# Softmax layer of a hybrid decoder step: GpSimd's scaling by 1/sum as a product of two tensors, the second one column repeated along the row

## Chip, cores and metric

One core of one Trainium2 chip runs the whole program. The metric is the device time of one execution in microseconds (us), lower is better. Engines are named as in the profile: PE is TensorE, DVE is VectorE, ACT is ScalarE, POOL is GpSimd, SP is SyncE.

## What is computed

The program is one inference step of a two-layer decoder trunk for a prompt of 1024 positions (model width 1024, 16 heads of 64, 4 heads of keys and values) and for 8 sample sequences with one new token each and 2048 past positions in pages of 128. Layer 0 uses stick-breaking attention, layer 1 forgetting attention (FoX), whose weights are a softmax. Each layer is followed by an output projection and a convolutional feed-forward part. What the change touches is the softmax of layer 1:

```python
decay = cum[..., pos][..., None] - cum[..., None, :]
visible = key_pos[None, :] <= pos[:, None]
p = jax.nn.softmax(jnp.where(visible, z + decay, -jnp.inf), axis=-1)
o = jnp.einsum('bngqs,bsnd->bqngd', p.astype(v.dtype), v)
```

All of it is in f32.

## The kernel before

The function `attention(l, first)` is built twice, for l = 0 and l = 1; `fox` is true for l = 1 and chooses the softmax form. The prompt's attention is cut into 128 steps N: 16 heads of 8 steps, one for each block of 128 query rows. The blocks of a head come in the order 0, 7, 1, 6, 2, 5, 3, 4 (`ORDER`), and a block i works on L = (i + 1) * 128 keys, so that the L of the steps of a head are 128, 1024, 256, 896, 384, 768, 512, 640. An odd step of the numbering is thus always a long one (1024, 896, 768, 640). A prompt row tile is 128 partitions by L values; four such buffers (`rows`) are used in turn.

A step of layer 1 goes through the engines in this order:

- PE, `scores(N)` (L1583, L1588): products of queries and keys into PSUM, and the causal mask. Issued three steps ahead.
- DVE, `read_scores(N)` (L1798, L1801): adds the decay and takes the row maximum, writes `rows` and the negated maximum into the `stat` tile.
- ACT, `mid(N)` (L1983): the exponential in place, with its row sum into `stat`.
- DVE, `invert(N)` (L1806): the reciprocal of the sum into column 3 of `stat`.
- POOL (L2095): multiplies the row tile by that column, in place, and releases `s_w`.
- PE, `turn(N)` (L1605): transposes the tile block by block, in groups of four blocks, into PSUM.
- ACT and DVE in turn, `copy_turned(N)` (L2007, L1815): copy the groups to SBUF.
- PE, `values(p)` (L1620), once for every two steps: products with V. ACT (L2013) and DVE (L1821, L1823) bring the sum out.

The order of the work on each engine is written out by hand, as one loop over N per engine, each engine with its own sequence and in order. The parts that matter here: on DVE, a step is `invert(N + 1)`, `read_scores(N + 2)`, `copy_turned(N)`, and at some steps `low_queries` or `low_keys`, then `store_o`. On ACT, a step is the copy of the right half of an output, `copy_turned(N)`, then `mid(N + 2)`. On PE, a step is `turn(N)`, `scores(N + 3)`, every second time `values`, then pieces of the sample sequences' work. POOL does the scaling of step N and, once for a head, the rounding of the next queries (L2086), and at four steps that of keys (L2082).

Once for each head from the third on, DVE's `low_queries` (L1767) subtracts the rounded queries from the queries: two inputs in SBUF, 64 partitions by 1024. It stands in DVE's step N where N is a multiple of 8, that is behind `invert(N + 1)` for the head's step of 1024 keys. There are 14 of them in the layer (heads 1 to 14 have one beside their step of 1024 keys, heads 0 and 15 have none). `low_keys` (L1761) is the same for keys, four times.

```python
def low_queries(h):
    dve.wait_ge(s_qhi, h + 1 - first.HEADS)
    nc.vector.tensor_tensor(queries[h % 2][half(h + 1), :], qT[half(h), h // 2, 0:SEQ],
                            queries[h % 2][half(h), :].bitcast(F32), ALU.subtract).then_inc(s_q, 1)
```

Beside the prompt's steps runs the work of the sample sequences: in the first half of the layer PE turns and scores the key pages (L1631, L1648, L1657, "key part" below), then DVE sums log-forget values and reduces the samples' softmax (L1846, L1852, L1867, L1878, L1883), and in the last 49 steps PE multiplies with the value pages (L1695, L1706, "value part").

Of the kernel before, what the change touches and what calls it, by code (L numbers as in the profile page):

```python
# [17 lines left out]
ALU = mybir.AluOpType  # L18
ACT = mybir.ActivationFunctionType
AX = mybir.AxisListType  # L20
P = 128
# [9 lines left out]
def trunk_program(nc, x_prompt, x_sample, cache_k, cache_v, cache_logf, state_conv, page_table,  # L31
# [26 lines left out]
    with ctx:  # L58
# [78 lines left out]
        def sem(name):  # L137
            guard = nc.semaphore(name)
            mine.append((guard, guard.__enter__()))
            return mine[-1][1]  # L140
# [424 lines left out]
        def half(h):  # L565

            return slice((h % 2) * HALF, (h % 2 + 1) * HALF)
# [800 lines left out]
        ROWS = 4  # L1368
# [14 lines left out]
        def attention(l, first):  # L1383
# [8 lines left out]
            def tile(name, shape, dt=F32, end=W + WBYTES):  # L1392
                n = 4
                for x in shape[1:]:
                    n *= x
                t = at(f"{name}_{l}", shape, off[0], dt)
                off[0] += n + (-n % 32)
                assert off[0] <= end, name
                return t

            ident_q, mask_q = tile("ident_q", [P, P], F32R), tile("mask_q", [P, P], F32R)
            rows = [tile(f"rows{j}", [P, SEQ]) for j in range(ROWS)]
# [4 lines left out]
            stat = tile("stat", [P, 4, 4])  # L1407
# [28 lines left out]
            s_z, s_mid, s_read, s_w = (sem(f"at_{n}_{l}") for n in ("scores", "mid", "scores_read", "weights"))  # L1436
# [59 lines left out]
            def keys_of(N):  # L1496
                return (block_of(N) + 1) * P

            def two_banks(N):
                return not fox and block_of(N) >= 4  # L1500

            def uppers(N):
                return sum(1 for M in range(N + 1) if two_banks(M))
# [20 lines left out]
            def queries_at(N):  # L1524

                h = (N + 3) // ST + 1
                return [h] if (N + 3) % ST == 1 and 2 <= h < NH else []

            def keys_at(N):

                return [(h // HG + 1, j) for j in range(2) for h in queries_at(N - 1 - j)
                        if h % HG == 1 and h // HG >= 1 and h // HG + 1 < NKV]

            with phase() as block:
# [542 lines left out]
                @block.gpsimd  # L2077
                def _(pool):
                    def high_keys(g, j):
                        pool.wait_ge(s_z, HG * ST * (g - 1))  # L2080
                        side = (g, 1 - g)[j]
                        nc.gpsimd.tensor_copy(k_hi[half(side), g % 2, :], kvT[half(g), g // 2, 0:SEQ]).then_inc(s_khi, 1)  # L2082

                    def high_queries(h):
                        pool.wait_ge(s_z, ST * (h - 1))
                        nc.gpsimd.tensor_copy(queries[h % 2][half(h), :], qT[half(h), h // 2, 0:SEQ]).then_inc(s_qhi, 1)  # L2086

                    if not fox:
                        nc.gpsimd.memset(skip[:, P:SEQ], 0.0).then_inc(s_once, 1)
                    nc.gpsimd.memset(qd[:, :, :, :], 0.0).then_inc(s_qd, 1)  # L2090
                    for N in range(STEPS):
                        L = keys_of(N)
                        if fox:
                            pool.wait_ge(s_rc, N + 1)
                            nc.gpsimd.tensor_scalar(rows[N % ROWS][:, 0:L], rows[N % ROWS][:, 0:L], stat[:, N % 4, 3:4], None,  # L2095
                                                    ALU.mult).then_inc(s_w, 1)
                        else:
                            if N == 0:
                                pool.wait_ge(s_once, ONCE)
                            pool.wait_ge(s_sig, N + 1)  # L2100
                            nc.gpsimd.tensor_tensor(rows[N % ROWS][:, L - P:L], rows[N % ROWS][:, L - P:L], tri_strict[:, :],
                                                    ALU.mult).then_inc(s_diag, 1)
                            pool.wait_ge(s_diag, N + 1)
                            c1 = L
                            if two_banks(N):
                                c1 = 512
                                pool.wait_ge(s_read_up, uppers(N))
                                nc.gpsimd.tensor_tensor(rows[N % ROWS][:, c1:L], rows[N % ROWS][:, c1:L],
                                                        keep[N % PB][:, SEQ - L + c1 + 1:SEQ + 1], ALU.mult).then_inc(s_w_up, 1)
                            pool.wait_ge(s_read, N + 1)  # L2110
                            nc.gpsimd.tensor_tensor(rows[N % ROWS][:, 0:c1], rows[N % ROWS][:, 0:c1],
                                                    keep[N % PB][:, SEQ - L + 1:SEQ - L + c1 + 1], ALU.mult).then_inc(s_w, 1)
                        for h in queries_at(N):
                            pool.wait_ge(s_w, N + 1)
                            high_queries(h)
                            pool.wait_ge(s_qhi, h + 1 - first.HEADS)
                        for g, j in keys_at(N):
                            pool.wait_ge(s_w, N + 1)
                            high_keys(g, j)
                            pool.wait_ge(s_khi, 2 * (g - first.GROUPS) + 1 + j)  # L2120
                    out.slab.low(pool, 0)
# [49 lines left out]
```

## Time and profile before

| | |
|---|---|
| median of 3 runs | 2832.91 us (2830.50 to 2833.17) |
| the profiled execution, its time | 2832.23 us |
| its span in the profile | 2830.5 us |
| PE busy | 2698.7 us, 95% |
| DVE busy | 1396.8 us, 49% |
| ACT busy | 938.3 us, 33% |
| POOL busy | 1012.4 us, 36% |
| prompt attention of layer 1 on POOL (L2095) | 1576.2 to 1957.5 us from the span's start |

Rows of groups read: line, engine, operation, output <- inputs, shapes, count, then busy us and mean ns of one, then the engine's idle time before them and what ended it. Timeline rows read: start in us from the span's start, duration in us, engine, line, operation, shapes, count, and in brackets the idle time before it and who ended it. An "x2" with one shape joins two instructions of different shape that ran back to back. Rows of waits read: who waited, for whom, us in total, times, the longest. PE is the matmul, PEld its weight load.

### The profile page before, as it was taken

What the parts mean: (1) busy time and instruction counts of PE and PEld (TensorE: products, weight loads), DVE (VectorE), ACT (ScalarE), POOL (GpSimd) and SP (SyncE); (2) the same over time, 40 slices, a digit from 0 to 9 for tenths busy, and PEclk for the clock granted to TensorE, in tenths of its full rate; (3) what the DMA queues carried; (4) which work ended last, traced back from release to release, by engine and by line L of the source; (5) the groups of instructions that cost most, each with busy time, mean ns of one, the idle gap of its engine ahead of it and who ended that gap; (6) DMA issues with size and microseconds to landing.
All of it is one profiled execution on the core that took longest, in us unless ns stands there. A gap on an engine that the chain in (4) does not pass through costs nothing. (4 is left out here: it accounts for less than half of the span.)

```text
span 2830.5 us, 49710 instructions
## 1 busy us (share of the span) xinstructions
PE 2698.7 (95%) x18940; PEld 2516.8 (89%) x18940; DVE 1396.8 (49%) x2105; ACT 938.3 (33%) x1553; POOL 1012.4 (36%) x647
## 2 busy tenths in 40 slices
PE   8989978899999999999999999787999999999998
PEld 7977756699999999999999777566999999999998
DVE  3168878744333333333552566776443333333345
ACT  4148866622111112111321476354222111111112
POOL 2136657612222222222221466575122222222221
PEclk9999989899999999999999999899999999999999
DMA  4123214311111111111111443243111111111111
GB/s 154 49 66 103 86 35 118 104 60 45 45 45 45 51 53 45 45 45 51 44 49 38 121 128 90 70 140 106 60 45 45 45 45 48 56 45 45 45 45 68
DMA packets 176338, 185.31 MB, mean 65 GB/s; under 512 B 30326, under 2 KB 165967, under 8 KB 175860
## 3 DMA queue, kind: packets, MB, share of 16 engines
q1 hardware_dynamic: 173580, 172.66, 19.8%
q10 hardware_dynamic: 2448, 9.44, 1.0%
q8 instruction: 98, 1.61, 0.2%
q0 software_dynamic: 144, 1.05, 0.1%
q14 instruction: 68, 0.56, 0.1%
HBM read 173.24 MB, written 10.04 MB: 65 GB/s over the span
## 5 line engine op out<-in xcount | busy, mean ns | idle before, releaser
L484 PE MATMUL psum<-x_hi,w_hi 128*128 128x344 f32 x2688 | 576.5, 323 | 9.8 <-POOL w_lo L535 7.3
L484 PE MATMUL psum<-x_lo,w_hi 128*128 128x344 f32 x2688 | 570.3, 320 | 0.0
L484 PE MATMUL psum<-x_hi,w_lo 128*128 128x344 f32 x2688 | 568.0, 320 | 0.0
L484 PEld LDWEIGHTS psum<-x_hi,w_hi 128*128 128x128 f32 x2688 | 450.1, 188 | 12.2 <-issue 9.4
L484 PEld LDWEIGHTS psum<-x_lo,w_hi 128*128 128x128 f32 x2688 | 454.7, 189 | 0.0
L484 PEld LDWEIGHTS psum<-x_hi,w_lo 128*128 128x128 f32 x2688 | 448.5, 188 | 0.0
L1128 POOL TENSOR_TENSOR act_lo<-gate,act_hi 128x1032 fp32r<-128x1032 f32 x44 | 106.4, 2417 | 702.0 <-ACT act_hi L1086 702.0
L938 POOL TENSOR_TENSOR w_lo<-raw,w_hi 128x2048 fp32r<-128x2048 f32 x44 | 203.5, 4625 | 421.2 <-ACT w_hi L934 421.2
L1141 DVE TENSOR_TENSOR xT<-psum,xT 128x1032 f32<-128x1032 f32 x168 | 206.9, 1232 | 261.6 <-PE psum L484 257.4
L2095 POOL TENSOR_SCALAR rows<-rows,stat 128x128 f32<-128x128 f32 (+7 forms) x128 | 219.8, 1727 | 147.3 <-DVE stat L1806 146.7
L1149 DVE TENSOR_TENSOR a_pad<-psum,rstd 128x1032 f32<-128x1032 f32 x44 | 54.2, 1233 | 384.4 <-PE psum L484 384.4
L1605 PEld LDWEIGHTS psum<-ident,rows 128*128 128x128 f32 x1152 | 129.8, 144 | 117.5 <-issue 62.0
L1605 PE MATMUL psum<-ident,rows 128*128 128x128 f32 x1152 | 188.6, 289 | 42.8 <-POOL rows L2095 28.4
L934 ACT ACTIVATE w_hi<-raw 128x2048 fp32r<-128x2048 f32 x44 | 84.3, 1916 | 417.5 <-DMA raw<-in_ffn_w_b_dram 210.8
L1084 ACT ACTIVATE conv<-conv 128x1032 f32<-128x1032 f32 x44 | 46.9, 1066 | 518.6 <-DVE conv L1172 518.6
L484 PE MATMUL psum<-act_hi,down_hi 128*128 128x344 f32 x996 | 211.0, 320 | 0.9 <-DVE xT L1141 0.9
L484 PE MATMUL psum<-act_hi,down_lo 128*128 128x344 f32 x996 | 211.6, 321 | 0.0
L484 PE MATMUL psum<-act_lo,down_hi 128*128 128x344 f32 x996 | 209.5, 318 | 0.0
L1620 PE MATMUL psum<-wt,tokv 128*64 128x128 f32 x2304 | 174.2, 286 | 8.3 <-DVE oT L1821 7.9
L1620 PEld LDWEIGHTS psum<-wt,tokv 128*64 128x64 f32 x2304 | 143.2, 142 | 41.0 <-issue 28.1
L1583 PE MATMUL psum<-k_hi,queries 128*128 128x512 f32 (+3 forms) x384 | 157.9, 414 | 12.9 <-DVE keep L1787 5.9
L484 PEld LDWEIGHTS psum<-act_hi,down_hi 128*128 128x128 f32 x996 | 166.1, 188 | 4.1 <-issue 2.8
(259 smaller groups left out, 4237.1 us busy)
## 6 DMA issues: line engine op xcount, KB each, us to landing
kpage<-in_cache_k_dram SPq DMA_DIRECT2D x256, 128.0 KB, 2.0
vpage<-in_cache_v_dram SPq DMA_DIRECT2D x256, 128.0 KB, 2.0
raw<-in_ffn_w_a_dram SPq DMA_DIRECT2D x22, 1024.0 KB, 5.2
raw<-in_ffn_w_b_dram SPq DMA_DIRECT2D x22, 1024.0 KB, 5.2
raw<-in_ffn_w_down_dram SPq DMA_DIRECT2D x22, 1024.0 KB, 4.9
raw<-in_w_qkv_dram SPq DMA_DIRECT2D x10, 1024.0 KB, 5.2
ncum<-ncum_scratch ACTq DMA_DIRECT2D x16, 512.0 KB, 4.0
raw<-in_w_o_dram SPq DMA_DIRECT2D x6, 1024.0 KB, 5.0
```

Of the source, the lines that this page charges most:

```text
L484: last = nc.tensor.matmul(out[:, c, 0:NG], w[:, k, cols], r(k)[:, c * NG:(c + 1) * NG], start=(k == 0 and part == 0), stop=(k == kt - 1 an ...
L934: nc.scalar.activation(dst, src, ACT.Copy).then_inc(self.s_hi, 1)
L938: nc.gpsimd.tensor_tensor(dst, src, hi.bitcast(F32), ALU.subtract).then_inc(self.s_lo, 1)
L1084: nc.scalar.activation(conv[m][:, :], conv[m][:, :], ACT.Gelu_apprx_tanh).then_inc(s_gelu, 1)
L1128: nc.gpsimd.tensor_tensor(act_lo[:, m, :], gate[m][:, :], act_hi[:, m, :].bitcast(F32), ALU.subtract).then_inc(s_alo, 1)
L1141: nc.vector.tensor_tensor(thirds(xT[:, t, :]), acc[side][:, :, 0:NG], thirds(xT[:, t, :]), ALU.add).then_inc(s_added, 1)
L1149: nc.vector.tensor_tensor(thirds(a_pad[m][:, 2:2 + TOK]), acc[0][:, :, 0:NG], thirds(rstd[:, :]), ALU.mult).then_inc(s_acopy, 1)
L1583: last = nc.tensor.matmul(out[:, c0:c1], q, keys[:, h // HG % 2, c0:c1], start=(keys is k_hi), stop=(keys is k_lo))
L1605: last = nc.tensor.transpose(t_ps[g % TB][:, (j - j0) * P:(j - j0 + 1) * P], rows[N % ROWS][:, j * P:(j + 1) * P], ident[:, :])
L1620: last = nc.tensor.matmul(o_ps[p % 2][m % 2][:, e * P:(e + 1) * P], tokv[:, j, kv], wt[p % 2][:, wt_columns(2 * p + e, j, j + 1)], start=( ...
L2095: nc.gpsimd.tensor_scalar(rows[N % ROWS][:, 0:L], rows[N % ROWS][:, 0:L], stat[:, N % 4, 3:4], None, ALU.mult).then_inc(s_w, 1)
```

## The change

In layer 1, POOL's multiplication of a row tile by the reciprocal of its sum is written as `tensor_tensor` with the column `stat[:, N % 4, 3:4]` repeated along the row as second tensor, in place of `tensor_scalar` with that column as its scalar operand. Output, first input, wait and release are unchanged, and so is all of layer 0.

```diff
                         if fox:
                             pool.wait_ge(s_rc, N + 1)
-                            nc.gpsimd.tensor_scalar(rows[N % ROWS][:, 0:L], rows[N % ROWS][:, 0:L], stat[:, N % 4, 3:4], None,
-                                                    ALU.mult).then_inc(s_w, 1)
+                            nc.gpsimd.tensor_tensor(rows[N % ROWS][:, 0:L], rows[N % ROWS][:, 0:L],
+                                                    stat[:, N % 4, 3:4].broadcast_to([P, L]), ALU.mult).then_inc(s_w, 1)
```

## Rows read from the trace of the kernel before

**Rows 1.** The page's busy times, and one piece of the chain that ended last.

```profile
PE 2698.7 (95%) x18940; PEld 2516.8 (89%) x18940; DVE 1396.8 (49%) x2105; ACT 938.3 (33%) x1553; POOL 1012.4 (36%) x647
...
1966.52 98.59 PE psum L484 x612
```

**Rows 2.** Waits of PE: key part 1602 to 1760, then 1760 to 1958.

```profile
PE psum L1605 <- POOL rows L2095: 2.3, 6, 0.4
...
PE psum L1605 <- POOL rows L2095: 23.2, 23, 3.8
...
PE psum L1695 <- DMA vpage<-in_cache_v_dram: 2.9, 5, 0.7
```

**Rows 3.** Busy time by head (start:end, length, PE, PEld, DVE, ACT, POOL, clock, DMA, GB/s).

```profile
1626.34:1650.13 23.79, 22.79 (x223) 17.92 (x223) 15.19 (x53) 16.73 (x40) 14.75 (x10) 1.00 0.47 126
...
1770.53:1802.12 31.59, 25.31 (x159) 17.97 (x158) 26.76 (x56) 11.16 (x26) 14.84 (x9) 0.89 0.27 80
...
1850.85:1871.63 20.78, 18.35 (x187) 14.40 (x187) 15.23 (x47) 10.65 (x26) 14.75 (x9) 1.00 0.51 143
```

**Rows 4.** Timeline of one head in the value part, POOL, PE, ACT.

```profile
1850.85 3.75 POOL L2095 TENSOR_SCALAR rows<-rows,stat 128x1024 f32<-128x1024 f32 x2 [2.24 <-DVE stat L1806]
...
1853.74 1.09 PE L1605 MATMUL psum<-ident,rows 128*128 128x128 f32 x8 [1.66 <-POOL rows L2095]
...
1854.94 0.60 ACT L2007 ACTIVATE wt<-psum 128x512 f32<-128x512 f32 x1 [2.43 <-PE psum L1605]
1855.43 1.03 ACT L1983 ACTIVATE rows<-rows,stat 128x896 f32<-128x896 f32 x1
...
1856.85 3.75 POOL L2095 TENSOR_SCALAR rows<-rows,stat 128x896 f32<-128x896 f32 x2 [2.25 <-DVE stat L1806]
...
1859.43 0.98 PE L1605 MATMUL psum<-ident,rows 128*128 128x128 f32 x7 [0.27 <-POOL rows L2095]
...
1864.24 0.87 PE L1605 MATMUL psum<-ident,rows 128*128 128x128 f32 x6 [0.43 <-POOL rows L2095]
```

**Rows 5.** Groups by form: the scaling on POOL, its four long forms.

```profile
L2095 POOL TENSOR_SCALAR rows<-rows,stat 128x1024 f32<-128x1024 f32 x16 | 45.5, 2846 | 49.9 <-DVE stat L1806 49.9
L2095 POOL TENSOR_SCALAR rows<-rows,stat 128x896 f32<-128x896 f32 x16 | 40.4, 2527 | 39.8 <-DVE stat L1806 39.8
L2095 POOL TENSOR_SCALAR rows<-rows,stat 128x768 f32<-128x768 f32 x16 | 35.3, 2207 | 28.9 <-DVE stat L1806 28.9
L2095 POOL TENSOR_SCALAR rows<-rows,stat 128x640 f32<-128x640 f32 x16 | 30.2, 1887 | 12.1 <-DVE stat L1806 11.8
```

**Rows 6.** Groups by form: products and a difference of two tensors on POOL.

```profile
L2111 POOL TENSOR_TENSOR rows<-rows,keep 128x512 f32<-128x512 f32 x80 | 87.5, 1094 | 37.1 <-DVE keep L1787 36.7
...
L2108 POOL TENSOR_TENSOR rows<-rows,keep 128x128 f32<-128x128 f32 x16 | 6.6, 413 | 1.8 <-DVE keep L1782 0.6
...
L938 POOL TENSOR_TENSOR w_lo<-raw,w_hi 128x2048 fp32r<-128x2048 f32 x44 | 203.5, 4625 | 421.2 <-ACT w_hi L934 421.2
```

**Rows 7.** Timeline in layer 0: a POOL product, and DVE's query difference begun inside it.

```profile
368.15 1.10 POOL L2111 TENSOR_TENSOR rows<-rows,keep 128x512 f32<-128x512 f32 x1
368.30 2.03 DVE L1767 TENSOR_TENSOR queries<-qT,queries 64x1024 fp32r<-64x1024 f32 x1
...
518.85 1.22 DVE L1767 TENSOR_TENSOR queries<-qT,queries 64x1024 fp32r<-64x1024 f32 x1
```

**Rows 8.** Timeline in layer 1: the same DVE operation inside POOL's scaling.

```profile
1626.34 3.75 POOL L2095 TENSOR_SCALAR rows<-rows,stat 128x1024 f32<-128x1024 f32 x2 [3.61 <-DVE stat L1806]
1627.04 1.48 DVE L1767 TENSOR_TENSOR queries<-qT,queries 64x1024 fp32r<-64x1024 f32 x1
...
1629.75 0.15 DVE L1801 TENSOR_SCALAR stat<-stat 128x1 f32<-128x1 f32 x1
...
1851.36 1.67 DVE L1767 TENSOR_TENSOR queries<-qT,queries 64x1024 fp32r<-64x1024 f32 x1
...
1854.59 0.15 DVE L1801 TENSOR_SCALAR stat<-stat 128x1 f32<-128x1 f32 x1
```

## The prediction

> **What bounds the kernel now.** I read the busy shares first: PE is busy 95% of the span, POOL 36%, so a cheaper POOL instruction is worth only what PE idles for it [rows 1]. Behind the attention of layer 1 the chain that ended last is PE's projection without a gap, from 1966.52 us on [rows 1], so that what the attention gains or loses arrives at the end in full. Layer 0 isn't touched.
>
> The waits come next [rows 2]. PE waits for POOL's scaled rows in two very different stretches: 2.3 us in the key part (1602 to 1760 us, some seven heads), and 23.2 us in 23 waits from 1760 to 1958. The key part is filled by PE (22.79 of 23.79 us for a head [rows 3]), the value part isn't (18.35 of 20.78).
>
> The timeline of a head in the value part shows the loop that holds it [rows 4]. POOL begins the row tile of 1024 keys at 1850.85, PE turns it at 1853.74, ACT copies what is turned and only then, being in order, starts the exponential of the step after next (1855.43), DVE inverts the sum, and POOL begins the tile of 896 at 1856.85: 6.00 us, of which POOL's instruction is 2.85 [rows 5]. Four such links, 1024 to 896 to 768 to 640 and to the next head's 1024, are the 20.78 us of a head. POOL's duration is in each of them. The short steps (128 to 512) lie beside.
>
> **The price of the new instruction.** The scaling costs 2846, 2527, 2207 and 1887 ns for the long forms [rows 5], 2.50 ns for each element of a row. No row shows a product whose second tensor is one repeated column. The nearest are POOL's products of two f32 row tiles: 413 ns at 128 and 1094 at 512 [rows 6], which is 186 ns and 1.77 for each element. The difference with a rounded output has 4625 at 2048 [rows 6]: with the same 186 ns, 2.17. I take 1.77, as the operation, the output, the first operand and even the odd word at which the second one lies are the same (keep starts one word in, the column is word 3 of 4). 2.17 is the other end by rows of two tensors; as the repeated column could also be read worse than a plain tensor, the row of the present instruction, 2.50, and beyond it half again of that, stays in the range as a rival. By 1.77 the long forms take 2.00, 1.77, 1.55 and 1.32 us and save 0.85, 0.75, 0.66 and 0.57; by 2.17 they save 0.44, 0.40, 0.36 and 0.31.
>
> The Trainium skill (GPSIMD Engine Reference, section on engine selection) calls operations with one tensor input on GpSimd roughly line-rate and those with two about 2x slower than VectorE's, and its section with the side-by-side cycle accounting has about 2.6 cycles an element for two tensors, 2.17 ns at 1.2 GHz. By the first the change costs time, by the second it gains the lower of the two savings above; the trace has the one-input scaling as the slower of the two at equal length, and the measurement decides.
>
> **What the product does to DVE.** Inside every tile of 1024 keys of heads 1 to 14, DVE runs its query difference with two inputs in SBUF. Undisturbed it takes 1.22 us [rows 7]. Begun 0.15 us into a POOL product of 1.10 us it took 2.03 [rows 7]: it got going 0.96 us after the product's start, 0.14 before its end. Begun 0.70 and 0.51 us into the scaling of 1024, it took 1.48 and 1.67 [rows 8]: both times it got going 0.97 us after the scaling's start, though that lasts 2.85. So the present scaling keeps DVE's difference out for its first 0.97 us only, a product for nearly its whole length. With a product of 2.00 us the difference ends 1.86 + 1.22 = 3.08 us after POOL's start, where it ends at 2.19 now. The Trainium skill (SBUF — State Buffer, section on who interferes with whom) says that a VectorE instruction with two SBUF inputs contends with a GpSimd instruction that reads SBUF and that the later one blocks; the product rows agree, the scaling rows only for a third of its length.
>
> Behind the difference DVE inverts and reads the scores of 896, whose negated maximum the exponential needs: 1.38 us later in the head of 1626 (1628.52 to 1629.90 [rows 8]), 1.71 where a copy of sample sums lies between (1853.03 to 1854.74). It will be there at 3.08 + 1.38 = 4.46 us, or 4.79. The exponential begins at 4.58 now [rows 4]. So with heads 1 to 14 the link 1024 to 896 stays 6.0 us long, or grows by 0.2: **what the product gains at 1024 keys is handed back by DVE.** DVE's copy of turned rows behind it comes some 0.9 us later; PE needs it at the next values product, over 6 us after POOL's start, which covers it. Once that cover were gone PE would wait the same 0.9.
>
> **The sum.**
> - Head 0 has no query difference: 0.8.
> - Key part: PE's waits for POOL go, as the longest is 0.4 and the tile is there 0.85 earlier: 2.3. All else is PE's own work.
> - 1760 to 1770: 0.5 by the same price, as DVE's sums of later pages bound it next.
> - The head 1770 to 1802: DVE is busy 26.76 of 31.59 us [rows 3] and loses 0.9 at the difference: 0.5.
> - Heads 9 to 13. In the links without the difference the loop saves 0.75 + 0.66 + 0.57 = 1.98 a head. PE's own work caps it. Turn of 1024 comes 0.85 earlier of an idle 1.66, but the turn of 896 waits for POOL still and gains 0.5 to 0.75; that of 768 gains 1.2 to 1.4 (PE's idle 0.43 there [rows 4] and what was gained before); the turn of 640 is PE-bound then. 1.5 a head, five heads: 7.5.
> - Heads 14 and 15: PE waits for value pages too, 2.9 us in all [rows 2], which stay: 1.0 each, 2.0.
>
> Together 13.6 us. The profiled execution took 2832.2 us (span 2830.5), 0.7 below the median of the three runs, 2832.9. 2832.9 - 13.6 = 2819.3, I say 2819. By 2.17 ns an element the difference ends late enough to delay the exponential by 0.3, and five heads at 0.8 with the rest shrunk in the same way give 8: 2825.
>
> **Rivals.**
> - *The port isn't held.* The product with a column releases DVE early, as the scaling does; the second operand is hardly a stream. Then the link of 1024 saves 0.85 too, a head's loop 2.83, capped by PE's idle 2.36 a head [rows 4]. Ten heads or so gain up to 0.7 more: 20 us, 2813. For it: the scaling rows. Against it: every product in the trace holds the port.
> - *The column is slow, and the port is held for it* (slower). DVE's difference ends at the product's length + 1.08 us. At r ns an element this delays the exponential by 1.02 r - 1.9 us and the three other links change by 6.06 - 2.30 r; a head of the value part breaks even at r = 2.4. At 2.50, the present rate, the delay is 0.65 and the other links give back 0.3: +0.35 a head, and in the key part the 896 tile then comes some 0.5 late for PE, seven times each: +6, 2839. At 3.0 it is +24, 2857. For it: one column repeated is the very thing that the scaling reads, and that is the slow one today. Against it: nothing here shows a product over 2.17.
> - *Nothing.* The product with a column is built as the same scaling, or the rate falls near 2.4: 2833.
>
> A measurement of this kernel tells about 0.2% (5.7 us) from no change.
>
> **How the numbers follow.** Forecast with held port at 1.77 to 2.17 ns: 0.58, its own range 2816 to 2826. Port not held: 0.12. Nothing: 0.11. Slow column: 0.19. Faster by over 0.2% is 0.58 + 0.12 less a little for the weak end: 0.69. Same 0.12, slower 0.19. The range from 2811 to 2841 leaves out the slow column's worse half and a sliver below.
>
> **What would show it.** Right: L2095 as TENSOR_TENSOR of 2.00 us at 1024 and 413 ns at 128; L1767 in layer 1 at some 2.6 us in place of 1.67; the link 1024 to 896 still 6.0 us, that of 896 to 768 shorter by 0.7; head 1850 some 19.3 us long; PE's waits for POOL in the late part down by about ten us. Wrong: L1767 unchanged (port not held), a 1024 tile of over 2.6 us (slow column), or PE's waits gone with the time unchanged, a wait for DVE in their place.

## The result, and the profile after

The changed kernel takes 2828.48 us (median of 15 runs, 2826.49 to 2830.69), the one before 2832.91 (15 runs beside them, 2830.15 to 2834.44): a ratio of 0.9985, 95% interval 0.9978 to 0.9992. It is faster by 4.4 us, a third of the 13.6 that the sum gave, and within the 0.2% that I had called the same. The profiled execution's span fell from 2830.5 to 2826.6 us.

The new instruction, by form, and the step that DVE's query difference takes beside it. First the groups by form of the kernel after (two of the eight), then its timeline of the head that [rows 4] and [rows 8] show, on POOL, PE, ACT and DVE:

```profile
L2095 POOL TENSOR_TENSOR rows<-rows,stat 128x1024 f32<-128x1024 f32 x16 | 30.3, 1895 | 59.5 <-DVE stat L1806 59.5
...
L2095 POOL TENSOR_TENSOR rows<-rows,stat 128x128 f32<-128x128 f32 x16 | 6.4, 401 | 9.3 <-DVE stat L1806 9.1
```

```profile
1845.61 1.90 POOL L2095 TENSOR_TENSOR rows<-rows,stat 128x1024 f32<-128x1024 f32 x1 [2.98 <-DVE stat L1806]
...
1847.56 1.09 PE L1605 MATMUL psum<-ident,rows 128*128 128x128 f32 x8 [0.70 <-POOL rows L2095]
...
1846.14 2.44 DVE L1767 TENSOR_TENSOR queries<-qT,queries 64x1024 fp32r<-64x1024 f32 x1
...
1850.33 1.05 ACT L1983 ACTIVATE rows<-rows,stat 128x896 f32<-128x896 f32 x1 [0.98 <-DVE stat L1801]
...
1851.74 2.47 POOL L2095 TENSOR_TENSOR rows<-rows,stat 128x896 f32<-128x896 f32 x2 [1.94 <-DVE stat L1806]
```

Two readings. The tile of 1024 keys takes 1.90 us in place of 2.85 [rows 5], and PE turns it sooner. But the difference now takes 2.44 us in place of 1.67 [rows 8], the exponential of 896 waits 0.98 us for DVE, and POOL begins the tile of 896 6.13 us after that of 1024, where it was 6.00 [rows 4]. In the heads on either side of this one that link is 5.80 us long.

The waits of PE for the key part (first view) and from 1760 to 1958 us (second view), to be held against [rows 2]:

```profile
PE psum L1605 <- ACT kt L2020: 2.4, 12, 0.4
PE psum L1657 <- DVE wt L1815: 1.4, 2, 0.8
PE psum L1631 <- DVE score L1833: 1.2, 3, 0.4
```

```profile
PE psum L1605 <- POOL rows L2095: 10.1, 13, 2.8
PE psum L1695 <- DMA vpage<-in_cache_v_dram: 6.7, 5, 2.5
PE psum L1706 <- DVE vsum L1896: 4.4, 3, 2.5
```

PE's waits for POOL are gone in the key part and down from 23.2 to 10.1 us behind it. In the key part waits for DVE stand in their place (2.6 us), in the late part waits for value pages, 6.7 us where there were 2.9, and for DVE's copy of the samples' sums (L1896), 4.4 us where there were 2.9.

Between the starts of the 1024 tiles, head by head, the two kernels differ so (us; profiled executions; the key part is from head 1 to head 7):

| stretch | before | after | change | forecast |
|---|---|---|---|---|
| head 0 | 24.62 | 24.09 | -0.5 | -0.8 |
| key part, six heads | 142.66 | 144.17 | +1.5 | -2.3 |
| head 7 | 25.62 | 25.32 | -0.3 | -0.5 |
| head 8 | 31.59 | 30.82 | -0.8 | -0.5 |
| heads 9, 10, 11 | 69.51 | 63.36 | -6.2 | -4.5 |
| heads 12, 13 | 43.66 | 46.41 | +2.8 | -3.0 |
| heads 14, 15 | 42.20 | 42.00 | -0.2 | -2.0 |

The miss lies in two places: the key part (3.8 us), and everything from head 12 on (7.6); the other heads gained 1.5 more than forecast. In the key part the granted clock is 1.00 in both kernels, and its heads take the same time, to 0.1 us, in every kernel here that has the same instructions in them. From head 8 on the granted clock of a head differs from one profiled execution to the next (head 9 has 0.75 before and 0.86 after, head 13 has 1.00 and 0.93), so that a head's time there can be off by 1 to 3 us for a reason other than the change.

### The profile page after: what moved, and what is told of

Read it like the earlier page. It is cut to its first block and busy times, and to the rows that moved or that the text cites. A ratio compares the mean times of both kernels' runs of the same rounds, so it can differ in the third digit from the quotient of the medians.

```text
span 2826.6 us, 49710 instructions
## 1 busy us (share of the span) xinstructions
PE 2698.6 (95%) x18940; PEld 2517.1 (89%) x18940; DVE 1406.7 (50%) x2105; ACT 938.6 (33%) x1553; POOL 938.9 (33%) x647
## 5 line engine op out<-in xcount | busy, mean ns | idle before, releaser
L2095 POOL TENSOR_TENSOR rows<-rows,stat 128x128 f32<-128x128 f32 (+7 forms) x128 | 146.2, 1148 | 217.3 <-DVE stat L1806 217.1
```

What stands on the lines that cost most here:

```text
L2095: nc.gpsimd.tensor_tensor(rows[N % ROWS][:, 0:L], rows[N % ROWS][:, 0:L], stat[:, N % 4, 3:4].broadcast_to([P, L]), ALU.mult).then_inc(s_w, 1)
```

## Experiments

Theory A has a part for each of the two places. In the key part, DVE's held-up difference makes PE wait for DVE's copies. From head 12 on, the value pages come at the rate at which SP issues them: in both kernels SP's issues for layer 1's value pages stand 1.09 us apart at least and 1.11 in the median. The rivals: the key part is longer through ACT's copies or PE's own order, and pages are late by the DMA engines' rate. Each kernel below was timed in five rounds beside the kernel before; times are medians, ratios are to the kernel before of the same chip, with the 95% interval.

**1. DVE's difference one step earlier**, where POOL has only the tile of 128 keys: once in the changed kernel, once in the kernel before.

```diff
-                        for h in queries_at(N - 2):
+                        for h in queries_at(N - (1 if fox else 2)):
                             low_queries(h)
```

> The changed kernel with DVE's query difference of layer 1 one step earlier, where POOL's tile is the short one of 128 keys. Theory A (the product holds the port, DVE's late difference makes PE wait for DVE's copies in the key part, and the rate at which SP issues value pages caps the late part): L1767 takes 1.22 us instead of 2.44, the link 1024 to 896 falls from 5.8 to about 5.1 us, the six heads of the key part (144.2 us in the changed kernel, 142.7 before) fall to 141 or 142, the late part gains only as much more as its value pages start earlier, so the time falls by 2 to 3 us to about 2826. Rival B (the key part is longer because of ACT's copies or PE's own order, not because of DVE): the key part stays at 144 and the time at 2828.5.

> The kernel before with DVE's query difference one step earlier. Theory A: the scaling kept the difference out for less than 0.5 us, and that was hidden behind POOL's 2.85 us, so L1767 falls from 1.68 to 1.22 us and the time stays at 2832.9 within 1 us; the key part stays near 142.7. If moving the difference is itself what gains (place in DVE's order, not the port), this kernel gains the same 2 to 3 us as the changed one.

Measured: 2831.11 us in the changed kernel (0.9998, 0.9989 to 1.0007), 2838.21 in the one before (1.0022, 1.0013 to 1.0031). The difference takes what it takes undisturbed, in groups by form (first the changed kernel, then the one before):

```profile
L1767 DVE TENSOR_TENSOR queries<-qT,queries 64x1024 fp32r<-64x1024 f32 x14 | 17.8, 1273 | 0.4
```

```profile
L1767 DVE TENSOR_TENSOR queries<-qT,queries 64x1024 fp32r<-64x1024 f32 x14 | 17.1, 1220 | 0.4
```

For the key part A holds: 141.22 us, three less than the changed kernel's 144.17, and PE's waits for DVE there fall to 0.4. In the loop too: the link from 1024 to 896 is 5.04 us in head 10, for 5.80 in the changed kernel. But both times were forecast wrong: the move isn't free. In the kernel before it costs 6 us, 0.9 of them in the key part and some 4 in heads 7 and 8 (27.00 and 33.97 us for 25.62 and 31.59), where DVE's sums for the samples stand in the same order. I did not settle by which wait. In the changed kernel the 3 us won are lost again in heads 7 and 8 (25.99 and 33.22 us for 25.32 and 30.82); from head 9 on the two are equal (151.9 and 151.8), with 9.3 us of waits for value pages. The profiled execution was the fastest of its 11, 2828.78 us, so it doesn't show all that the median lost. Like with like, product against scaling with the difference out of the way, the product gains 7.1 us, 2.4 of them in the key part (143.59 to 141.22), for which the forecast had 2.3.

**2. The product everywhere but at 1024 keys, and there alone** (the second kernel has `L < SEQ` as its condition).

```diff
-                            nc.gpsimd.tensor_tensor(...)
+                            if L == SEQ:
+                                nc.gpsimd.tensor_scalar(...)
+                            else:
+                                nc.gpsimd.tensor_tensor(...)
```

> The changed kernel with the tile of 1024 keys scaled as before and the product for the seven shorter tiles. Theory A: the 1024 tile gained nothing as a product, since DVE handed it back, and it cost the key part 1.5 us. So the key part returns to 142.7 or less, L1767 to 1.67 us, and the time is 1 to 2 us below the changed kernel, 2827. Rival (the 1024 product does bring part of the gain): 2829 to 2831.

> The kernel before with the product for the tile of 1024 keys alone. Theory A: L1767 at 2.44 us, the link 1024 to 896 stays at 5.8 to 6.0 us, PE waits for DVE's copies in the key part, which is 1 to 2 us longer than before, and the late part gains next to nothing: 2833 to 2834.5, no faster than before. Rival (what a product saves at 1024 reaches PE): 1 to 2 us faster, 2831.

Measured: all but 1024 as a product 2829.73 us (0.9993, 0.9984 to 1.0002); 1024 alone 2833.76 (1.0008, 0.9999 to 1.0017). The key parts are the cleaner reading, as the granted clock is 1.00 in both. Busy times of the key part, first with the product at 1024 alone, then with all but 1024 (columns: the window, its length, busy time and count of PE, PEld, DVE, ACT and POOL, the granted clock, DMA share, GB/s):

```profile
1598.78:1742.96 144.18, 139.22 (x1318) 109.25 (x1316) 99.48 (x319) 100.09 (x237) 85.05 (x56) 1.00 0.49 129
```

```profile
1601.22:1743.71 142.49, 138.67 (x1320) 109.22 (x1318) 95.51 (x319) 99.83 (x237) 68.62 (x57) 1.00 0.48 129
```

The product at 1024 alone reproduces the changed kernel's 144.2 us, and without it the part is at 142.5, as before. DVE is busy 4 us more in the first, 99.48 against 95.51: its difference is kept waiting behind the product in each of the six heads. The time of the first kernel, no better than before, says that what the product saves at 1024 doesn't reach the end when it stands alone. The second's time missed its forecast of 2827 and lies in the range of the rival, by which the product at 1024 brings a part of the gain. By its ratio it is not clearly below or above the changed kernel. At a granted clock of 1.00 in both, its heads 10 and 11 take 20.27 and 19.79 us for 20.06 and 19.41 in the changed kernel: beside shorter products, the one at 1024 is worth 0.2 to 0.4 us a head in the loop. So the key part's 1.7 us are shown, and what they would bring to the whole time by themselves is not.

**3. Short tiles alone**, 128 to 512 keys as products, the long ones scaled.

```diff
+                            if L > 512:
+                                nc.gpsimd.tensor_scalar(...)
+                            else:
                                 nc.gpsimd.tensor_tensor(...)
```

> The product for the tiles of 128 to 512 keys alone, the four long ones scaled as before. The forecast said that short tiles lie beside the loop: 2832.9, no change (within 1 us), PE's waits for POOL as before. Rival (the short ones carry a part of the 4.4 us): 2831 or less.

Measured 2832.19 us (0.9998, 0.9989 to 1.0007). Short tiles lie beside the loop.

**4. What paces the value pages.** In the first pair, layer 1's value pages are taken in fixed order, so that SP reads no page number. These two kernels leave the look-up in the page table out, and so compute the samples' attention of layer 1 with other pages:

```diff
+                            if fox:
+                                sp.dma_start(vpage[u % V_SLOTS][:, j, :],
+                                             cache_v[l, 2 * u + j].rearrange("t g d -> t (g d)"))...
+                                continue
                             pid = sp.value_load(...)
```

> The kernel before, with layer 1's value pages taken in fixed order, so that SP reads no page number from the table (that look-up is left out, for this layer's values alone). Theory A (SP's issue loop, at least 1.09 us for a page in both kernels, sets when value pages come): the spacing of page issues can fall to about 0.6 us, PE's waits for value pages (2.9 us) go and SP waits for PE instead; the loop over POOL bounds the late part as before, so 2 to 3 us faster, 2830. Rival (pages are late by the DMA engines' rate or their latency): spacing and waits as they were, 2832.9.

> The changed kernel with the same fixed pages. Theory A: the 6.7 us that PE waits for value pages and some 2 us of its waits behind them go; the late part (first 1024 tile of head 8 to the end on POOL), 182.6 us in the changed kernel, falls to 175 to 178; time 2822 to 2824, that is 7 to 9 us below the kernel before with fixed pages, where it was 4.4 with the look-up. Rival: the same 4.4 us as with the look-up, and PE still waits for pages.

Measured: before with fixed pages 2826.86 us (0.9986, 0.9977 to 0.9995), after with fixed pages 2820.90 (0.9960, 0.9946 to 0.9974). The rival is out: the median spacing of the issues falls to 0.48 us, and PE waits for no value page in either. The sizes were forecast less well: before gained 4.8 us against its own neighbours where 2 to 3 were expected, and the product's gain is 6.0 us where 7 to 9 were. SP's own waits from 1820 to 1950 us, first in the changed kernel, then in it with fixed pages, tell who was behind whom:

```profile
SPq L1557 <- PE psum L1695: 1.6, 6, 0.3
```

```profile
SPq L1558 <- PE psum L1699: 56.2, 25, 4.2
```

With the look-up SP hardly ever waits for PE: it is the slower one. Without it SP waits 56 us. The whole stream of 112 issues takes the same time before (first view) and after (second view):

```profile
1823.81 126.77 SPq L1558 DMA_DIRECT2D vpage<-in_cache_v_dram  x112
```

```profile
1820.27 126.49 SPq L1558 DMA_DIRECT2D vpage<-in_cache_v_dram  x112
```

It starts 3.5 us sooner after the change and ends 3.8 us sooner, and the attention on POOL ends 4.0 us sooner (1957.5 and 1953.5 us). The two longest parts of an issue are the read of the number and the issue proper, by line in the changed kernel (ns min/median/max); with the register arithmetic between them all parts are 0.8 us together, with gaps between them:

```profile
L1557 SPq TENSOR_LOAD <-pages x128: 262/267/454, 1784.7 to 1945.7; - x128
...
L1558 SPq DMA_DIRECT2D vpage<-in_cache_v_dram x128: 331/333/864, 1785.6 to 1946.4; - x128
```

In the second pair nothing is left out: SP reads the numbers of the 24 pages behind the first 16 in the time in which it would only wait for PE's first value product.

```diff
+        EARLY = 24
...
                     sp.wait_ge(s_cp, 4)
+                    early = {}
                     for u in range(UNITS):
+                        if u == V_SLOTS and fox:
+                            for q in range(2 * u, 2 * u + EARLY):
+                                early[q] = sp.value_load(pages[0:1, q:q + 1], min_val=0, max_val=POOL - 1)
                         if u >= V_SLOTS:
                             sp.wait_ge(s_vu, (u - V_SLOTS) // 2 + 1)
                         for j in range(2):
-                            pid = sp.value_load(...)
+                            pid = early[2 * u + j] if 2 * u + j in early else sp.value_load(...)
```

> The changed kernel, complete, in which SP reads the page numbers of the 24 value pages behind the first 16 while it would only wait for PE. Theory A: 24 issues lose 0.45 to 0.5 us each, so the stream ends up to 11 us sooner or is held by PE; PE's waits for value pages nearly go; 2823 to 2825. Rival (rate of the DMA engines): no change, 2828.5.

> The kernel before with the same 24 page numbers read ahead. Theory A: its waits for value pages are 2.9 us in all and at its end, 1 to 3 us faster, 2830 to 2832; the gain of the product over it is then 6 to 8 us in place of 4.4. Rival: no change, 2832.9.

Measured: 2822.68 us after (0.9970, 0.9957 to 0.9982), 2829.29 before (0.9992, 0.9983 to 1.0001). The product's gain is 6.6 us here, and 6.0 with fixed pages, for 4.4 with the pages as they were. From the 1024 tile of head 9 to that of head 14 the changed kernel needs 104.54 us and the one before 112.23: 7.7 less, for which the forecast had 7.5. That this comes so close is in part luck: heads 10 to 13, at a granted clock of 1.00 in both, give 5.0 (85.68 to 80.66) where the forecast had 6.0, and head 9 gives 2.7 at 0.81 and 0.86. The cap isn't quite gone with 24 numbers either, as PE still waits 4.9 us for pages in heads 14 and 15.

The changed kernel against its version with 24 numbers also says what pages cost it: head 12 takes 21.75 and 19.62 us, at 1.00 in both, head 13 24.66 and 21.58 at 0.93 and 1.00. In a third kernel, with 24 numbers and scaled heads (the second of the next experiment), head 13 is at 0.93 too, PE waits only 0.2 us there for pages, and it takes 23.06 us, 1.5 more than at 1.00. So up to 1.5 of the 3.1 us that the changed kernel loses in head 13 go with the clock and not with the pages.

**5. More numbers ahead, and the versions put together.** 40 numbers instead of 24; 24 numbers with the 1024 tile of heads 1 to 8 scaled; 24 numbers with the difference moved. The first two edits, against the kernel with 24 numbers ahead:

```diff
-        EARLY = 24
+        EARLY = 40
```

```diff
-                            nc.gpsimd.tensor_tensor(...)
+                            if L == SEQ and N // ST in range(1, 9):
+                                nc.gpsimd.tensor_scalar(...)
+                            else:
+                                nc.gpsimd.tensor_tensor(...)
```

> The changed kernel with 40 page numbers read ahead in place of 24. Theory A: PE's remaining 4.9 us of waits for value pages, at the end of the stream, go for the most part: 1 to 3 us below the one with 24, 2820 to 2822. Rival: no change, 2822.7.

> The changed kernel with 24 page numbers read ahead, and the 1024 tile of heads 1 to 8 (key part and the head after it) scaled as before. Theory A: the key part falls from 144.2 to 142.5 us, since the scaling lets DVE's difference in early; the late part keeps 177.7. So 1.5 us below the changed kernel with numbers ahead: 2821. Rival (the key part is bound otherwise): 2822.7, as that one.

> The changed kernel with 24 page numbers read ahead and DVE's difference one step earlier. Theory A: key part 141.2, as in the run with the difference moved; the step earlier costs some 2 us in the head 1767 to 1800 and leaves PE waiting for DVE's output sums, so with pages in time 2821 to 2824, near the changed kernel with numbers ahead. If the pages alone had spoilt the moved difference: 2819.

Measured, in this order (40 numbers, the scaled heads, the moved difference): 2820.60 us (0.9954, 0.9941 to 0.9968), 2820.62 (0.9959, 0.9945 to 0.9972) and 2824.04 (0.9966, 0.9952 to 0.9979). With 40 numbers PE's wait for value pages is down to 1.7 us, from 4.9 with 24:

```profile
PE psum L1701 <- DMA vpage<-in_cache_v_dram: 1.7, 1, 1.7
```

The first two are complete kernels 12 to 13 us faster than the one before and 7 to 9 faster than the changed one by their ratios; between them the measurement makes no difference, and their intervals overlap with that of 24 numbers alone. The key part of the second is 142.49 us, as theory A has it. Its profiled late part is two us longer (179.8 for 177.7): head 8, whose 1024 tile is scaled there, by 1.5 us at a granted clock of 0.85 for 0.94, and head 13 by 1.5 at 0.93 for 1.00, less 0.9 in heads 14 and 15. Moving the difference brings nothing here either.

## Why the prediction was wrong

- **What bounds the kernel, and the loop.** Right. The loop from POOL over PE's turn, ACT's copy and exponential to POOL is what the late part runs on: the head whose 1024 tile starts at 1845.61 us (head 11), undisturbed by pages, fell from 20.78 to 19.41 us (forecast 19.3), the links of 896 and 768 by 0.85 and 0.66. Over heads 10 to 13 with the page numbers read ahead it is 1.25 us a head, for 1.5 in the sum.
- **The price.** The direction and the nearest rows were right, the rate better than taken: 401 ns at 128 and 1895 at 1024 are 1.67 ns an element, for 1.77 of two row tiles and 2.50 of the scaling. The Trainium skill (GPSIMD Engine Reference, section with the side-by-side cycle accounting) has about 2.6 cycles an element for two tensors, 2.17 ns at 1.2 GHz; this product is below it. Its section on engine selection has operations with one tensor input at roughly line rate and those with two at about half of VectorE's speed; here the scaling, with one tensor input, is slower by half (2846 ns for 1895).
- **The held port.** Right. If it then ran its undisturbed 1.22 us, DVE's difference got going 1.75 us after the product's start (1846.14 + 2.44 - 1.22 against 1845.61), 0.15 before its end, so it was kept out for nearly all of it. The Trainium skill (SBUF — State Buffer, section on who interferes with whom) says that of a VectorE instruction with two SBUF inputs and a GpSimd instruction that reads SBUF, the one that came first keeps the shared ports for its whole length; the product agrees to 0.15 us. The gain at 1024 keys was handed back in the loop for the most part, as forecast: of 0.95 us the link keeps 0.2 in heads 10 and 12 (5.80 us for 6.00) and none in head 11 (6.13), and with the difference out of the way it is 5.04.
- **The key part failed, as a step and in sign.** I let PE's 2.3 us of waits for POOL go and said that DVE's copies, 0.9 us later, are covered because PE needs them only at the next values product over 6 us on. That named one reader and forgot another. PE also waits for DVE's copies when it needs their PSUM bank back, for turning the next key page (L1631) and the samples' scores (L1657), and in the first head of the key part it needs one 4.2 us after POOL's start and gets it at 4.6. The timeline of the kernel after, POOL, DVE and PE:

```profile
1601.35 1.89 POOL L2095 TENSOR_TENSOR rows<-rows,stat 128x1024 f32<-128x1024 f32 x1 [4.58 <-DVE stat L1806]
...
1601.88 2.44 DVE L1767 TENSOR_TENSOR queries<-qT,queries 64x1024 fp32r<-64x1024 f32 x1
...
1605.62 0.28 DVE L1833 COPY score<-psum 128x32 f32<-128x32 f32 x2
...
1605.95 0.66 PE L1631 MATMUL psum<-ident,kpage 128*128 128x128 f32 x4 [0.42 <-DVE score L1833]
```

  Cost: 3.8 us of the miss. Shown by the product at 1024 alone (144.18) against all but 1024 (142.49) and the moved difference (141.22).
- **Heads 12 and 13 failed, by a cap that the sum left out.** I read PE's 2.9 us of waits for value pages as a fixed sum that stays, in heads 14 and 15 alone. They were the first sign of a second bound, almost as tight as the loop: SP issues 112 pages one by one from the first value product on, 1.09 us each at least, 126 us in both kernels, and the late part can't end before the last is in. While PE got ahead by 6.6 us up to head 12, SP was ahead by the 3.5 us by which its stream began sooner. PE, which had not waited for pages in these two heads, now waits 2.1 and 2.5 us. The two heads are 5.8 us over the forecast, and 5.2 longer than with the numbers read ahead. The 4.6 us of waits are shown to be SP's by the fixed pages and by the numbers read ahead; up to 1.5 us of head 13 go with its lower clock. Heads 9 to 11 gained 1.7 more than forecast, and there the clock helped: head 9 had 0.75 before and took 26.55 us at 0.81 in the kernel before with numbers ahead, for 27.25.
- **Heads 14 and 15 failed too, by 1.8 us, and pages alone don't account for it.** PE's waits for pages in them fall from 2.9 to 2.2 us, and still the heads gain next to nothing. Beside head 14's tile of 1024 keys the held-up difference meets one more reader that the forecast forgot: PE's L1706 needs DVE's copy of the samples' sums, which stands behind the difference. The timeline of PE in the kernel before, then in the one after:

```profile
1920.60 0.61 PE L1706 MATMUL psum<-pick,vsum 128*128 128x8 f32 x4 [0.90 <-DVE vsum L1896]
```

```profile
1917.35 0.61 PE L1706 MATMUL psum<-pick,vsum 128*128 128x8 f32 x4 [2.47 <-DVE vsum L1896]
```

  The sum of these waits, 2.9 us before and 4.4 after, is 4.4 too with the product at 1024 alone, and 2.9 with the 1024 tile scaled or the difference moved. With the difference moved PE's waits for pages are 9.3 us instead, so while SP sets the pace the time may well have gone to pages anyway; that is argued and not shown. With fixed pages the two heads take 39.03 us in the changed kernel and 41.98 in the one before. How much of the 1.8 us belongs to which isn't settled, as the time of these heads differs too much: it runs from 39.0 to 42.6 us over the kernels here, with their granted clock between 0.86 and 1.00 and other waits for pages.
- **What is left over.** With the waits for pages gone or nearly gone the product gains 6.0 to 6.6 us by the medians, not 13.6. The key part takes 3.8 of what is missing; the rest is spread over the late part and is not resolved by one profiled execution of each kernel.
- **Rivals.** None of the three came. The port was held, the column was fast. The time stays within the 0.2% that the forecast called the same, a case to which it gave 0.12, but for another reason than the one it named. Nearest was the sign named for being wrong, waits for POOL replaced by a wait for DVE, which the key part shows. The cap no rival named, and SP's spacing stood in the trace of before.

## What to carry to other kernels

When a wait shrinks, look at the streams that run at their own pace beside the loop: if the issuer of a queue hardly waits for anyone, as SP here (0.9 us in 125 before), a small wait for its data can be a bound about to take over and not a fixed cost. Look at the granted clock of a stretch before a difference there is put down to the change. When an instruction on an in-order engine ends later, go through every semaphore that its followers signal, the ones that only hand a buffer back too. An operation's price on POOL comes from rows of its own form; fewer inputs is no promise of a cheaper one.

## What was not expected of the hardware

POOL's product with a repeated column (1.67 ns an element) was faster than its product of two different row tiles (1.77) and far faster than the scaling with the same column as scalar operand (2.50). The scaling kept DVE's two-input difference out for 0.97 us of its 2.85, the product for 1.75 of its 1.90. Why the scaling lets DVE in so early wasn't tried and stays open. SP needed at least 1.09 us, 1.11 in the median, for a transfer whose address comes from a table in SBUF, and 0.48 in the median for one with a fixed address.
